# Row sums for the first two norms taken from columns on GpSimd and TensorE, in a two-layer encoder trunk

## The diff under test

No rows of `mem` and `x` are loaded at the start. GpSimd squares the columns pair by pair and adds them up; TensorE multiplies the sum with a column of ones, which adds over partitions. `x`'s columns come in eight loads instead of two, and `mem`'s pairs are spread between the weights. TensorE multiplies zeros before the first operands are there. The side steps of the first 24 slabs become one list by step number. The loop over DeltaNet's first two groups is written out on all five engines.

```diff
+STAT_M_STEP, RESULT_STEP, KEYS_STEP, STAT_X_STEP = 8, 10, 12, 18
 # SyncE
-            def load_x_columns(half): ...        # two loads of 1 MB
-            def load_rows(src, name, m):
-                sp.dma_start(early_rows[m], src[0, m * P:(m + 1) * P]).then_inc(sem(f"{name}{m}"), 16)
+            def load_x_pair(p):
+                sp.dma_start(x_cols[:, 2 * p:2 * p + 2],
+                             x_columns[2 * p * P:(2 * p + 2) * P].rearrange("(k p) t -> p k t", p=P)
+                             ).then_inc(sem(f"x_pair_loaded{p}"), 16)
             for s in range(SLABS):
                 if s < 4:
                     load_mem_pair(s)
-                load(mem_w_kv[0], 0, 0, 0, s)
-                if s == 3:
-                    for p in range(4, 8):
-                        load_mem_pair(p)
-                    load_small()
-                if s in (4, 5):
-                    load_rows(mem, "mem_rows_loaded", s - 4)
+                    load(mem_w_kv[0], 0, 0, 0, s)
+                    if s == 3:
+                        load_mem_pair(4)
+                else:
+                    if s < 7:
+                        load_mem_pair(s + 1)
+                    load(mem_w_kv[0], 0, 0, 0, s)
+                    if s == 4:
+                        load_small()
             for s in range(SLABS):
                 load(mem_w_kv[0], 0, NB, 1, s)
-                if s in (0, 2):
-                    load_x_columns(s // 2)
-                if s in (4, 5):
-                    sp.wait_ge(sem(f"squares_summed{s - 4}"), 1)
-                    load_rows(x, "x_rows_loaded", s - 4)
+                load_x_pair(s)
 # TensorE
+            def token_sums(n, which):
+                may_fill(pe, n)
+                pe.wait_ge(sem("squares_added"), 16 * which + 16)
+                for m in range(2):
+                    mm = pe.matmul(aux[n % 4][:, 2 * m:2 * m + 2], square_sum[which][:, 2, m * P:(m + 1) * P], ones_column[:],
+                                   start=True, stop=True)
+                mm.then_inc(aux_filled[n % 4], 1)
+            def early_steps():
+                for step in range(3 * SLABS):
+                    if step == SMALL_STEP:
+                        small_columns()
+                    if step == STAT_M_STEP:
+                        token_sums(A_STAT_M, 0)
+                    if step == KEYS_STEP:
+                        keys()
+                    if step == STAT_X_STEP:
+                        token_sums(A_STAT_X, 1)
+                    yield
+            def spin(count):
+                for _ in range(count):
+                    pe.matmul(aux[3][:, 0:SEQ], pairY[:, 0, 0, :], pairY[:, 0, 0:2, :], start=True, stop=True)
+            pe.wait_ge(sem("filled_constants"), 3)
+            spin(2)
             pe.wait_ge(sem("identity_loaded"), 16)
             pe.wait_ge(sem("memory_gain_loaded"), 16)
             transposes(A_SMALL, [(0, small_rows[0:KT])])
-            beside(small_columns(), column_steps(0, 0, 0))
-            beside(keys(), chain(column_steps(1, 1, 0), column_steps(B_QM, R_QM, 8)))
+            spin(3)
+            beside(early_steps(), chain(column_steps(0, 0, 0), column_steps(1, 1, 0), column_steps(B_QM, R_QM, 8)))
 # SyncE, TensorE, ScalarE, VectorE, GpSimd, each
-            with pe.Fori(0, 2) as g:
+            for g in range(2):
 # ScalarE and VectorE: sum_squares of the rows goes, the rest moves into one early_steps() by step number;
 # ScalarE copies the token sums from PSUM:
+                    for at, n, k in ((STAT_M_STEP, A_STAT_M, 1), (STAT_X_STEP, A_STAT_X, 0)):
+                        if step == at:
+                            copy_aux(n, stat[:, k], src=aux[n % 4][:, 0:4].rearrange("p (m two) -> p m two", two=2)[:, :, 0])
 # GpSimd
-            norm(N_MEM)
-            norm(N_X)
+            def add_squares(which, src, loaded):
+                total = square_sum[which][:, 0]
+                added = sem("squares_added")
+                flat = lambda p: src[:, 2 * p:2 * p + 2].rearrange("p k t -> p (k t)")
+                pool.wait_ge(sem(f"{loaded}0"), 16)
+                pool.tensor_tensor(total, flat(0), flat(0), ALU.mult).then_inc(added, 1)
+                for p in range(1, 8):
+                    square = square_sum[which][:, 1 + 2 * (p % 2)]
+                    if p > 2:
+                        pool.wait_ge(added, 16 * which + 2 * p - 3)
+                    pool.wait_ge(sem(f"{loaded}{p}"), 16)
+                    pool.tensor_tensor(square, flat(p), flat(p), ALU.mult).then_inc(added, 1)
+                    pool.wait_ge(added, 16 * which + 2 * p)
+                    pool.tensor_tensor(total, total, square, ALU.add).then_inc(added, 1)
+                pool.wait_ge(added, 16 * which + 15)
+                pool.tensor_tensor(square_sum[which][:, 2, 0:SEQ], total[:, 0:SEQ], total[:, SEQ:], ALU.add).then_inc(added, 1)
+            def early_norm(r, n):
+                k = r == N_MEM
+                drained(pool, n)
+                inverse_root(rstd[:, k], stat[:, k], 2, 1.0 / D, EPS, "rstd_ready", 2 * r)
+            add_squares(0, mem_cols, "mem_pair_loaded")
+            early_norm(N_MEM, A_STAT_M)
+            add_squares(1, x_cols, "x_pair_loaded")
+            early_norm(N_X, A_STAT_X)
```

More of the change, by code:

```diff
@@ L76 @@
 PART_B = (4, 5)
-A_SMALL, A_KT, A_GATE, A_ATT0, A_DN = 0, 2, 6, 9, 21
+A_SMALL, A_STAT_M, A_KT, A_STAT_X, A_GATE, A_ATT0, A_DN = 0, 2, 3, 7, 8, 11, 23
 DA, DD, DE, DF, DG, DH, DI = 0, 6, 10, 14, 18, 22, 26
@@ L113 @@
 REFILL_OUT = ((), (), (0,), (1,), (2,), (3,), (), (4,), (5,), (6, 7))
-REFILL_FIRST = ((2,), (3,), (4,), (5,), (6,), (7,))
 SMALL_STEP = 3
+STAT_M_STEP, RESULT_STEP, KEYS_STEP, STAT_X_STEP = 8, 10, 12, 18
 ALONE = (19, 21, 23, 25)
@@ L219, in encoder_trunk @@
         zeros = sb(ctx, "zeros", [P, HALF])
+        ones_column = sb(ctx, "ones_column", [P, 2])
         rstd_diag = sb(ctx, "rstd_diag", [P, 2, P])
@@ L255, in encoder_trunk @@
         x_cols = h[:].rearrange("p m (k t) -> p (m k) t", k=KT // 2)
-        early_rows = [attnT[:].rearrange("p a b h i -> p (a b h i)"), state_out[:].rearrange("p a b n -> p (a b n)")]
+        square_sum = [t.rearrange("p (a n) -> p a n", a=4) for t in (attnT[:].rearrange("p a b h i -> p (a b h i)"),
+                                                                     state_out[:].rearrange("p a b n -> p (a b n)"))]
         early = dict(q=r1[:, 4096:5120].rearrange("p (m c) -> p m c", m=2),
@@ L446, in _ @@
             sp.wait_ge(sem("columns_split"), 32)
-            with sp.Fori(0, 2) as g:
+            for g in range(2):
                 sp.wait_ge(tile_used, g * 80 + (16 * B_DN1 - 16))
@@ L594, in keys @@
                     transposes(A_KT + hh, [(m * P, ktok[:, 0, m, hh * P:(hh + 1) * P]) for m in range(2)])
-                yield
             def late_keys():
@@ L611, in small_columns @@
             def small_columns():
-                for _ in range(SMALL_STEP):
-                    yield
                 pe.wait_ge(sem("rows_loaded"), 80)
                 transposes(A_SMALL + 1, [(0, small_rows), (P, conv_rows[:, 0, :]), (P + 90, conv_rows[:, 1, :])])
-                yield
+            def token_sums(n, which):
[21 more added lines that the diff above has]
+            spin(2)
             pe.wait_ge(sem("identity_loaded"), 16)
@@ L1096, in _ @@
                 split(0, p)
[L1098 to L1109, removed]
             def memory_result(b):
@@ L1139, in _, with early_steps @@
-            beside(first_refill(), block_steps(0, memory_result(0)))
-            beside(chain(keys(0, A_KT), x_refill(), x_squares()), chain(block_steps(1, memory_result(1)),
-                   block_steps(B_QM, lambda: copy_result(B_QM, R_QM % 2, 0, early["q"][:, 0], norm=N_X))))
+            def early_steps():
+                operands = ((2,), (3,), (4,), (5,), (6,), (7,)) + 3 * ((),) + REFILL[1:]
+                for step in range(3 * SLABS):
+                    for p in operands[step] if step < len(operands) else ():
+                        if step < SLABS:
+                            memory_hi(p)
+                        else:
+                            act.wait_ge(sem(f"x_pair_loaded{p}"), 16)
+                            slab_done(act, SLABS + p)
+                            column_hi(x_cols, p, GN_TOK)
+                    if step == SMALL_STEP + 1:
+                        n = A_SMALL + 1
+                        filled(act, n)
+                        act.activation(gains[:, KT:], aux[n % 4][:, KT:N_SMALL], ACT.Copy).then_inc(sem("other_gains"), 1)
+                        freed(act.activation(conv_w[:], aux[n % 4][:, P:P + 180], ACT.Copy), n)
+                        act.wait_ge(sem("other_gains"), 1)
+                    for at, n, k in ((STAT_M_STEP, A_STAT_M, 1), (STAT_X_STEP, A_STAT_X, 0)):
+                        if step == at:
+                            copy_aux(n, stat[:, k], src=aux[n % 4][:, 0:4].rearrange("p (m two) -> p m two", two=2)[:, :, 0])
```

(44 more changed lines are left out.)

## The computation

```python
def rmsnorm(x, g):
    x32 = x.astype(jnp.float32)
    y = x32 * lax.rsqrt(jnp.mean(jnp.square(x32), axis=-1, keepdims=True) + RMS_EPS)
    return (y * g.astype(jnp.float32)).astype(x.dtype)

mem_n = rmsnorm(mem, mem_norm_g)
h = x
for layer in range(2):
    xn = rmsnorm(h, tok_norm_g[layer])
    # layer 0: 12-head bidirectional DeltaNet, layer 1: gMLP gating; both project xn @ w_in
    mix, q_mem = mixer(xn, ...)
    mo = memory_attention(q_mem, mem_n, mem_w_kv[layer])      # kv = mem_n @ w_kv
    h = h + jnp.concatenate([mix, mo], axis=-1) @ tok_w_out[layer]
    h = h + jnp.square(jax.nn.relu(rmsnorm(h, ffn_norm_g[layer]) @ ffn_w1[layer])) @ ffn_w2[layer]
return rmsnorm(h, final_norm_g)
```

## The kernel as it stood

| | |
|---|---|
| time of the runs | 2391.57 us median (2384.93 to 2392.39) |
| profiled execution | 2390.0 us, span 2388.1 us |
| busy, share of the span | PE 98%, VectorE 65%, ScalarE 52%, GpSimd 7% |
| DMA | 423 MB, mean 177 GB/s |
| 0 to 10 us | PE 3.46 us busy, 230 GB/s |
| 10 to 20 us | PE 10.00 us busy, 372 GB/s |
| 20 to 30 us | PE 7.88 us busy, 387 GB/s |
| 30 to 60 us | PE 10.00, 10.00, 9.84 us busy; 347, 374, 312 GB/s |
| 60 to 70 us | PE 10.00 us busy, VectorE 10.00, ScalarE 8.99; 192 GB/s |

### Profiler output for the unedited kernel

The page is one execution under the profiler, slowest core; times in us unless marked ns, Lnnn a source line. Parts: engine busy times, 40 slices in busy tenths (PEclk is TensorE's granted clock), DMA queues, the critical chain, the costliest instruction groups (busy, mean ns, idle before and its releaser), DMA issues.

```text
span 2388.1 us, 37367 instructions
## 1 busy us (share of the span) xinstructions
PE 2345.1 (98%) x12006; PEld 1986.7 (83%) x12006; DVE 1555.1 (65%) x2481; ACT 1248.7 (52%) x2209; POOL 169.2 (7%) x123
## 2 busy tenths in 40 slices
PE   8999999999999999999999999999999999999998
PEld 6887877887888888888888888888888888888886
DVE  6668678678677675557765555556776655676554
ACT  6555645546455554445554455555555444555444
POOL 0022022022001100001100000000110000010000
PEclk9999999999999999999999999999999999999999
DMA  9564354353256666666666666566666666666665
GB/s 338 150 185 124 108 142 128 110 164 107 84 171 187 189 190 193 194 189 186 186 188 193 193 208 189 145 184 203 182 189 189 194 194 192 187 185 185 194 194 172
DMA packets 234175, 423.08 MB, mean 177 GB/s; under 512 B 27436, under 2 KB 35517, under 8 KB 233405
## 3 DMA queue, kind: packets, MB, share of 16 engines
q1 hardware_dynamic: 234045, 421.33, 60.0%
HBM read 419.14 MB, written 2.10 MB: 176 GB/s over the span
## 4 chain that ended last, share of the span: by engine, by line
PE 92%; issue 3%; DVE 2%; POOL 1%; DMA 1%; ACT 1%; DVEq 0%; POOLq 0%; SPq 0%; ACTq 0%
PE pair L516 18%; PE pair L518 18%; PE pair L517 18%; PE pair L535 10%; PE aux L535 10%; PE aux L537 5%; PE pair L537 5%; PE aux L707 4%; PE aux L564 2%; DVE r L1756 1%; POOL Y L2196 0%; POOL state_out L2199 0%; PE aux L760 0%; PE aux L748 0%; DVE w_lo L1528 0%
## 5 line engine op out<-in xcount | busy, mean ns | idle before, releaser
L1528 DVE TENSOR_TENSOR w_lo<-raw,w_hi 128x512 fp32r<-128x512 f32 x1536 | 1089.6, 735 | 619.7 <-ACT w_hi L1022 616.6
L1022 ACT ACTIVATE w_hi<-raw 128x512 fp32r<-128x512 f32 x1536 | 939.6, 633 | 773.3 <-DMA raw<-in_ffn_w 622.4
L516 PE MATMUL pair<-w_hi,xT 128*128 128x512 f32 x960 | 388.9, 405 | 17.3 <-DVE w_lo L1528 14.2
L516 PE MATMUL pair<-w_hi,hid_hi 128*128 128x512 f32 x1012 | 394.3, 390 | 0.0
L518 PE MATMUL pair<-w_hi,hid_lo 128*128 128x512 f32 x1012 | 393.8, 389 | 0.0
L517 PE MATMUL pair<-w_lo,hid_hi 128*128 128x512 f32 x1012 | 393.8, 389 | 0.0
L518 PE MATMUL pair<-w_hi,xT 128*128 128x512 f32 x960 | 376.5, 392 | 0.0
L517 PE MATMUL pair<-w_lo,xT 128*128 128x512 f32 x960 | 375.9, 392 | 0.0
L535 PE MATMUL pair<-xT,w_hi 128*128 128x512 f32 x1024 | 360.9, 396 | 0.4 <-DVE h L2014 0.2
L535 PE MATMUL aux<-xT,w_hi 128*128 128x512 f32 x1024 | 359.1, 395 | 0.0
L537 PE MATMUL aux<-xT,w_lo 128*128 128x256 f32 x1024 | 287.2, 280 | 0.0
(11 more groups left out here) (239 smaller groups left out, 1610.8 us busy)
## 6 DMA issues: line engine op xcount, KB each, us to landing
raw<-in_ffn_w SPq DMA_DIRECT2D x1024, 256.0 KB, 3.1
raw<-in_dn_w_in SPq DMA_DIRECT2D x208, 256.0 KB, 2.8
raw<-in_tok_w_out SPq DMA_DIRECT2D x128, 256.0 KB, 3.1
raw<-in_gm_w_in SPq DMA_DIRECT2D x112, 256.0 KB, 3.0
raw<-in_mem_w_kv SPq DMA_DIRECT2D x64, 256.0 KB, 3.8
r<-in_mem_columns SPq DMA_DIRECT2D x8, 256.0 KB, 6.2
h<-in_x_columns SPq DMA_DIRECT2D x2, 1024.0 KB, 7.3
h<-in_mem_columns SPq DMA_DIRECT2D x2, 1024.0 KB, 6.7
```

The source lines that it names most:

```text
L516: pe.matmul(acc, act_hi[:, kt, tokens], w_hi[:, slot], start=start, stop=False)
L1022: act.activation(w_hi[:, slot], raw[:, slot], ACT.Copy).then_inc(hi_ready, 1)
L1528: dve.tensor_tensor(w_lo[:, slot], raw[:, slot], w_hi[:, slot].bitcast(F32), ALU.subtract).then_inc(tiles_split, 1)
```

## Expected

TensorE, 98% busy, was taken to bound the kernel. Stalls 2, spins 1, tiny matmuls -0.6 and unrolled loop 1.5 sum to about 4 us gained; forecast 2386 us, range 2379 to 2393.

## On the chip

Change in run time: +0.61%.

The changed kernel takes 2408.17 us (median of seven runs, 2400.44 to 2410.15) beside 2391.80 us for the kernel before on the same chip (seven runs, 2384.93 to 2398.85). The ratio is 1.0061, with a 95% interval from 1.0045 to 1.0077: slower by 0.6%, outside the predicted range.

The account below looks back on a forecast made before the run.

Parts of the forecast that it names:

- it should just fit: First blocks: GpSimd's sum, 15 full passes at 1.46 us, ends near 28 us, before TensorE asks near 31.6 us.
- The strongest way to the other side: GpSimd passes beside VectorE take 2.3 us, first sum 7 us late, TensorE stands still: 2401 us; slower by over 0.3%: 0.09.
- The stalls of the kernel before for operand columns: Block 0: three TensorE waits, 2.1 us in all; pair-by-pair loads and 4 MB fewer rows win back about 2 us.
- The spins: Before the first real matmuls: five spins in idle time bring the fast pace forward, a gain of 1 us.
- The two small sums over partitions: Four tiny matmuls added on TensorE, a cost of about 0.6 us.
- The written-out loop: DeltaNet's first two groups: unrolling may spare a jump on each engine, a gain of 1.5 us.

## Afterwards

### Why the prediction was wrong

**The main cause.** The changed kernel took 2408.17 us, where 2386 us were forecast and the kernel before took 2391.80 us. GpSimd's passes over the columns read SBUF, the on-chip memory, and each one makes a two-input VectorE instruction beside it last 0.9 to 0.95 us longer. VectorE's remainder of a weight tile went from 0.69 to 1.65 us and that of an operand from 0.48 to 1.37 us while the passes ran; TensorE waits for exactly these. With 14 of the 15 passes of each sum left out the changed kernel took 2386.03 us instead of 2408.17 us, and TensorE reached the gate projection, its first work behind the three blocks, 17.3 us sooner. The kernel before with only the passes added, on unrelated data, went from 2393.96 to 2403.75 us. With memsets of 0.95 us each, which read nothing, in place of the passes the changed kernel took 2388.08 us.

The Trainium skill, "SBUF — State Buffer", section "Who interferes with whom", states that a VectorE instruction with two SBUF inputs contends with a GpSimd instruction that reads SBUF, and not with one that only writes it. By that rule passes cost and memsets do not, and the runs here agree: 1.65 us beside passes, 0.69 us beside memsets. The Trainium skill, same page, section "SBUF: two separate sides", says that the one that comes second waits for the whole instruction of the other. With copies in place of the passes, 0.62 us at their shortest, the subtraction gained only 0.40 us (0.69 to 1.09 us), so here the measurement decides.

**The step that failed.** The forecast priced the passes in GpSimd's own time only: 23 us from 4.5 us on, in time for TensorE, which was to ask for the sum at 31.6 us, so "it should just fit". That much was right: the first sum was done at 29.84 us. TensorE, held up, came for it at 44.30 us; without the passes it comes at 33.93 us, still later than 29.84 us. What failed was the overlap: it was taken to be free, and the price on VectorE, the engine that feeds TensorE, was put at nothing without a reason. In this stage a slab of two tiles needs four VectorE instructions, two of 0.69 us and two of 0.48 us, about 2.3 us, and TensorE takes 2.7 us for it (12 matmuls 0.23 us apart). With 0.9 us more for each the four take about 6 us, and TensorE waits.

**The price could be read from the trace before.** From 125 to 138 us GpSimd prepares DeltaNet's decay operands with passes of the same size, and VectorE's subtraction beside them stood there at twice its usual length:

```profile
L1528 DVE TENSOR_TENSOR w_lo<-raw,w_hi 128x512 fp32r<-128x512 f32 x10 | 12.9, 1358 | 4.8 <-ACT w_hi L1022 4.8
```

There it cost TensorE nothing (it is busy for all of the 40 us from 120 to 160 us), because VectorE had no operands to make as well and still idled 4.8 us.

**The strongest way to the other side** named the neighbourhood of the two engines but took the wrong one for the victim: GpSimd was to slow to 2.3 us a pass and come late, for 2401 us. In the changed kernel no pass took more than 1.62 us; VectorE slowed. (By the forecast's own figures, 15 passes of 2.3 us and a half pass from 4.5 us on end near 40 us, 8.5 us late and not 7.) That 2401 us lies nearer to the measured time than the forecast does is chance.

**TensorE's pace made it worse.** After idle stretches of 2.5 and 2.8 us the matmuls start 0.43 us apart instead of 0.23 us; the granted clock reads 0.83 in the stretches 10 to 20, 20 to 30 and 60 to 70 us, where the engine had just stood idle, and 1.00 there with the passes left out. So for part of each of these stretches TensorE ran at the lower of its two levels, 1.2 instead of 2.4 GHz. Some 18 matmuls at the slow pace are about 3.6 us, on top of nearly 11 us of waits.

**The other terms of the sum.** The stalls of the kernel before for operand columns, 2.1 us, shrank to 0.6 us in the run without the passes: 1.5 us gained where 2 us were forecast. The spins brought the first real matmuls to 0.23 us apart: close to all of the 2 us at the slow pace came back, where 1 us was forecast, though in the run without the passes the first of them starts 0.7 us later than in the kernel before (7.52 against 6.79 us). The two small sums over partitions cost TensorE 0.35 us each, 0.7 us where 0.6 us was forecast. Together that is 1.5 + 2.0 - 0.7 - 0.7, about 2 us, and without the passes TensorE is 2.3 us ahead at the gates. The written-out loop, forecast at 1.5 us, is not shown to bring anything, and no run changes the loop alone. From the inverse in DeltaNet's first group to that in the second the kernel before takes 176.76 us and, with the passes added, 179.20 us. The changed kernel takes 175.06 us, and 176.87, 176.64 and 176.69 us with its passes left out, replaced by memsets and replaced by copies.

**The forecast time.** Its sum, about 4 us off 2391.57 us, gives 2387.6 us and not the 2386 us stated. That the kernel without the passes takes 2386.03 us is partly chance. It gains 7.9 us on the kernel before (2393.96 us), 2.3 us of it up to the gate projection. Another 1.7 us comes between there and DeltaNet's first inverse, where the granted clock stays at 1.00 and the kernel before had 0.91 from 80 to 100 us, a term that the sum did not have. It is not the change's doing: in the kernel before with the passes added the clock stays at 1.00 there too.

**What stays open.** At the gate projection the passes cost 17.3 us. Over the whole kernel the profiled executions differ by 14.0 us (2400.44 and 2386.37 us) and the medians by 22 us, from two comparisons; the profiled execution of the changed kernel is its fastest. What its slower executions lose beyond that no trace here shows.

### What to carry to other kernels

Work moved to an idle engine is not free if it holds up the engine that feeds the bottleneck: look in the trace for a stretch where both already run together, and compare the mean of the same instruction there and elsewhere. Price the move by the number of instructions that meet, here 0.9 to 0.95 us for each VectorE instruction beside a two-input GpSimd pass, rather than by whether the idle engine will be done in time. And ask how much slack the feeding engine has in that very stretch, here 2.3 us of work in every 2.7 us: its share over the whole span (65%) says little.

### What the runs showed of the hardware that was not expected

- GpSimd passes and two-input VectorE instructions go in turn, and both get longer: four subtractions take 6.35 us beside passes that start every 1.3 to 1.6 us, and a GpSimd pass goes from 1.04 us alone to 1.2 to 1.6 us.
- GpSimd memsets of 0.95 us one after another leave the subtraction at 0.69 us; copies bring it to 1.09 us, two-input passes to 1.65 us.
- Spins on zeros from 1.9 us on let the first real matmuls run 0.23 us apart, and an idle stretch of 2.5 us a few microseconds later undid it.
